# Six gate tiles of a decoder layer's last stage computed earlier and kept in memory

**Profiler page.** The page is one execution under the profiler, slowest core; times in us unless marked ns, Lnnn a source line. Parts: engine busy times, 40 slices in busy tenths (PEclk is TensorE's granted clock), DMA queues, the critical chain, the costliest instruction groups (busy, mean ns, idle before and its releaser), DMA issues. The chain is left out here.

```text
span 1495.2 us, 30737 instructions; the slowest of 8 cores (1477.5 to 1495.2 us)
## 1 busy us (share of the span) xinstructions
PE 1252.0 (84%) x12456; PEld 896.7 (60%) x12456; DVE 711.8 (48%) x1424; ACT 541.6 (36%) x1125; POOL 368.4 (25%) x696
## 2 busy tenths in 40 slices
PE   4789999999999869947998945687777776899898
PEld 3545555777777657524665634566665665777672
DVE  4546662323524448654663756666566673322111
ACT  4444444111111037533543635655545552211000
POOL 2010000644338212103300003554335343100000
PEclk9999999999999979987999967998889988999999
DMA  8111111534353354548521012444333332526520
GB/s 232 45 28 32 32 46 44 130 96 119 95 159 92 100 171 117 160 103 209 120 56 38 1 46 58 84 94 81 77 77 89 69 69 50 146 88 197 186 74 30
DMA packets 222969, 139.81 MB, mean 94 GB/s; under 512 B 133562, under 2 KB 205809, under 8 KB 221835
## 3 DMA queue, kind: packets, MB, share of 16 engines
q1 hardware_dynamic: 219566, 131.25, 33.7%
q0 software_dynamic: 2896, 5.88, 1.3%
q10 hardware_dynamic: 368, 0.72, 0.2%
HBM read 103.28 MB, written 34.53 MB: 92 GB/s over the span
## 5 line engine op out<-in xcount | busy, mean ns | idle before, releaser
L467 PE MATMUL z_acc<-hT,z_wg 128*128 128x412 f32 (+1 forms) x464 | 167.6, 520 | 8.4 <-DVE z_xa L691 8.4
L467 PEld LDWEIGHTS z_acc<-hT,z_wg 128*128 128x128 f32 x464 | 89.4, 195 | 81.5 <-issue 81.5
L1699 PE MATMUL a_S<-ha 97*128 97x512 f32 (+1 forms) x128 | 69.9, 634 | 10.9 <-DMA ha<-qT 10.9
L3112 DVE TENSOR_SCALAR r_St<-r_SO,r_wc 128x64 f32<-128x64 f32 x128 | 36.2, 283 | 83.3 <-PE r_SO L2722 78.1
L2579 POOL TENSOR_TENSOR r_fine_xt<-r_fine_xt,r_fine_p 64x14 f32<-64x14 f32 (+6 forms) x224 | 70.9, 317 | 17.6
L2577 POOL TENSOR_TENSOR r_fine_p<-r_fine_xt,r_fine_g 64x14 f32<-64x14 f32 (+6 forms) x224 | 70.6, 315 | 17.5
L623 PE MATMUL z_acc<-hT,z_wg 128*128 128x265 f32 x320 | 73.7, 388 | 0.7 <-DMA z_wg<-in_w_in 0.7
L623 PEld LDWEIGHTS z_acc<-hT,z_wg 128*128 128x128 f32 x320 | 60.4, 190 | 12.3 <-DMA z_wg<-in_w_in 1.1
L1411 PE MATMUL p_zq<-pw_wz,hT 128*128 128x160 f32 (+2 forms) x272 | 54.4, 358 | 15.2 <-PEq L84 15.2
L1803 DVE TENSOR_REDUCE a_mx<-a_S 128x1 f32<-128x512 f32 x64 | 42.9, 674 | 35.8 <-PE a_S L1699 27.0
L837 ACT ACTIVATE z_st<-z_acc 128x304 f32<-128x304 f32 (+3 forms) x36 | 14.8, 416 | 123.1 <-PE z_acc L623 68.5
(11 more groups left out here) (598 smaller groups left out, 2910.8 us busy)
## 6 DMA issues: line engine op xcount, KB each, us to landing
z_wg<-in_w_in SPq DMA_DIRECT2D x18, 1024.0 KB, 6.8
ra<-zT SPq DMA_DIRECT2D x32, 256.5 KB, 3.5
kT<-p_qkT SPq DMA_DIRECT2D x16, 384.0 KB, 3.7
mg<-in_w_in SPq DMA_DIRECT2D x6, 1024.0 KB
mw<-in_w_in SPq DMA_DIRECT2D x5, 1024.0 KB, 5.4
z_wg<-in_w_in SPq DMA_DIRECT2D x9, 512.0 KB, 4.4
v_d<-p_vb SPq DMA_DIRECT2D x16, 256.0 KB, 3.3
a_vh<-v_d SPq DMA_DIRECT2D x8, 512.0 KB, 7.2
```

Of the source, the lines that this page charges most:

```text
L467: last = nc.tensor.matmul(acc[c][:, 0:tn], wt[:, u, k], hT[:, k, t0:t0 + tn], start=(k == 0), stop=(k == KD - 1))
L1699: last = nc.tensor.matmul(S[:, x, 0:cols], qh[:, h % 3, r * P:(r + 1) * P], kh[:, h % 3, x * W:x * W + cols], start=True, stop=not diag)
```

**Timings so far.**

| | us |
|---|---|
| runs (median of three) | 1499.25 (1496.09, 1499.25, 1568.51) |
| the profiled execution | 1496.97 |
| its span on the slowest core, core 3 | 1495.2 |
| spans of all cores | 1477.5 to 1495.2 |
| TensorE busy | 1252.0 (84%) |
| VectorE, ScalarE, GpSimd busy | 711.8, 541.6, 368.4 |
| TensorE idle before the transpose of the sample's maxima | 7.55 |
| TensorE idle in the first RWKV steps, gap by gap | 2.21, 1.78, 2.29, 1.82, 3.94 |

**Task.**

```python
h = rms_norm(x, p['norm_g'])
z = h @ p['w_in']
a_x, a_g, b_s, b_g, c_q, c_kv, c_pe, c_g, gate_logits = jnp.split(z, IN_SPLITS, axis=-1)
...
o_a = a_y * jax.nn.silu(a_g)              # RG-LRU
...
o_b = b_y * jax.nn.silu(b_g)              # RWKV-7
...
o_c = attend(q, ckv, c_pe) * jax.nn.silu(c_g)
g_a, g_b, g_c = jnp.split(jax.nn.sigmoid(gate_logits), N_BRANCH, axis=-1)
merged = g_a * (o_a @ p['w_oa']) + g_b * (o_b @ p['w_ob']) + g_c * (o_c @ p['w_oc'])
y = x + merged @ p['w_out']
```

**Patch.** Tiles 18 to 23 (units 9 to 11) have their gates computed before the last stage, and the tanh of each is kept: four in a new buffer `kg`, two at the end of the attention heads' buffer. Their 24 weight rows (3.1 MB) and `h_own` (1.1 MB) are loaded in prompt attention, into `mg` and `mw`, behind RWKV's own early loads. Tiles 18 and 19 are computed before the sample's maxima are transposed, tile 20 after its last product, and tiles 21 to 23 in RWKV's start and its steps -2 and -1, on the banks `SO`. The last stage loads and multiplies only the projections of these units. RWKV's load of `h_own` is gone, and its load of unit 0's weights waits until the six tiles are done.

```diff
+KEPT = 6
+KEPT0 = NT - KEPT
+LATER_UNITS = len(MERGE_UNITS) - KEPT // 2
...
 class Merge:
...
+        self.kept = [kg.take(i * GTOK, GTOK) if i < 4 else heads.t.take(3 * (OWN + T) - (KEPT - i) * GTOK, GTOK) for i in range(KEPT)]
+        self.kept_rows = [self.wg[1], mw.take(0, KD + 4, 2 * P)]
...
+    def load_kept(self, eng, A, h_d):
+
+        w_d = A["w_in"][0].rearrange("(k p) n -> p k n", p=P)
+        for i in range(0, KD, 4):
+            eng.dma_start(self.own[:, i:i + 4], h_d[:, i:i + 4]).then_inc(self.kept_in, 16)
+        for half, units in enumerate((((0, 8), (8, 12)), ((4, 12), (0, 4)))):
...
+                eng.dma_start(self.kept_rows[half][:, lo:hi], w_d[:, rows, c0:c0 + 2 * P]).then_inc(self.kept_in, 16)
+
+    def keep(self, pe, bank, i, k0=0, k1=KD):
+
+        for q in range(k0, k1):
+            half, row = divmod(i // 2 * KD + q, KD + 4)
+            last = self.nc.tensor.matmul(bank[:, 0:GTOK], self.kept_rows[half][:, row, i % 2 * P:(i % 2 + 1) * P], self.own[:, q], start=(q == 0), stop=(q == KD - 1))
+        if k1 == KD:
+            last.then_inc(self.kept_pe, 1)
+
+    def keep_out(self, act, bank, i):
+
+        act.wait_ge(self.kept_pe, i + 1)
+        self.nc.scalar.activation(self.kept[i], bank[:, 0:GTOK], ACT.Tanh, scale=0.5).then_inc(self.kept_a, 1)
...
     def load(self, eng, A, w):
         r, n = MERGE_UNITS[w]
+        if w >= LATER_UNITS:
+            load_projections(eng, A, self.wg[w % 2], BRANCHES[r], n, self.w_in[w % 2])
+            return
...
# prompt attention, SyncE, after the second last pass
                         ahead.load(sp, A)
+                        merge.load_kept(sp, A, h_d)
...
# sample attention, TensorE
+                pe.wait_ge(merge.kept_in, 16 * 6)
+                pe.wait_ge(ct_copied, NG)
+                merge.keep(pe, tc_flat, 0)
+                pe.wait_ge(squared, NK - 2)
+                merge.keep(pe, kn[0], 1)
                 pe.wait_ge(mx_ready, NG)
...
                 last.then_inc(pair_done, 1)
+                pe.wait_ge(merge.kept_a, 1)
+                merge.keep(pe, tc_flat, 2)
...
# sample attention, ScalarE
                 root(NG - 1)
+                merge.keep_out(act, tc_flat, 0)
+                merge.keep_out(act, kn[0], 1)
...
                 f(th[:], cg[:], ACT.Tanh, scale=0.5).then_inc(th_ready, 1)
+                merge.keep_out(act, tc_flat, 2)
...
# RWKV, TensorE
                 tr(R[:, 0:40], prow[:], ident[0:40, 0:40]).then_inc(par_pe, 1)
+                merge.keep(pe, SO[0], 3, 0, 4)
                 pe.wait_ge(prep, NPREP)
...
+                kept_at = {("lo", -2): (3, 4, 8), ("sq", -2): (4, 0, 4), ("nb", -1): (4, 4, 8), ("lo", -1): (5, 0, 8)}
+
+                def keep(stage, s):
+
+                    if (stage, s) in kept_at:
+                        i, k0, k1 = kept_at[stage, s]
+                        if i == 5:
+                            pe.wait_ge(merge.kept_a, 4)
+                        merge.keep(pe, SO[(i + 1) % 2], i, k0, k1)
...
# last stage, TensorE and ScalarE
                 for t in range(TAIL_TILES, NT):
-                    gate(t)
+                    if t < KEPT0:
+                        gate(t)
                     project(t)
...
-                for t in range(TAIL_TILES, NT):
+                for t in range(TAIL_TILES, KEPT0):
                     merge.gated(act, bank[2 * t % 8], t)
```

More of the change, by code:

```diff
@@ L1588, in _, with prompt_attention_phase @@
                       (copy_heads(v, scale_v, 1, 1, tB_v), 3), (low_rank, 0))
-def prompt_attention_phase(nc, A, O, ident, masks, zT, qT, kT, v_d, ocT, early, tables, ahead, heads):
+def prompt_attention_phase(nc, A, O, ident, masks, zT, qT, kT, v_d, ocT, early, tables, ahead, heads, merge, h_d):
     identb, causal = masks
@@ L1617, in prompt_attention_phase @@
         cg = p.sb("cg", [P, PASSES, OWN])
-        th = p.sb("th", [P, PASSES, OWN])
+        th = merge.t.take(0, PASSES, OWN)
         gate = p.sb("gate", [P, P])
@@ L1796, in _ @@
                         act.wait_ge(cg_in, 16)
-                        nc.scalar.activation(th[:], cg[:], ACT.Tanh, scale=0.5).then_inc(th_ready, 1)
+                        nc.scalar.activation(th, cg[:], ACT.Tanh, scale=0.5).then_inc(th_ready, 1)
             @block.vector
@@ L1848, in _ @@
                         v.wait_ge(th_ready, 1)
-                        nc.vector.scalar_tensor_tensor(out=cg[:], in0=th[:], scalar=1.0, in1=cg[:], op0=ALU.add, op1=ALU.mult).then_inc(cg_ready, 1)
+                        nc.vector.scalar_tensor_tensor(out=cg[:], in0=th, scalar=1.0, in1=cg[:], op0=ALU.add, op1=ALU.mult).then_inc(cg_ready, 1)
                 output(BODIES - 2)
@@ L1930, in prepare, with sample_attention_phase @@
         g.tensor_tensor(self.kr[:, 0:NK, R2:ROPE], kc[:, :, R2:ROPE], ks[:, :, 0:R2], ALU.add).then_inc(self.kr_ready, 1)
-def sample_attention_phase(nc, A, ident, ocT, early, mw):
+def sample_attention_phase(nc, A, ident, ocT, early, merge):
     with Phase(nc, "s") as p:
@@ L1957, in sample_attention_phase @@
         tc = p.ps("tc", [P, 4, P])
+        tc_flat = tc[:].rearrange("p q c -> p (q c)")
         tk = p.ps("tk", [P, P])
@@ L2223, in load_unit, with load_projections, __init__ @@
     eng.dma_start(u[:, KD:], A[("w_oa", "w_ob", "w_oc")[k]][0].rearrange("(k p) n -> p k n", p=P)[:, :, n * 2 * P:(n + 1) * 2 * P]).then_inc(projections, 16)
+def load_projections(eng, A, u, k, n, projections):
+    eng.dma_start(u[:, KD:], A[("w_oa", "w_ob", "w_oc")[k]][0].rearrange("(k p) n -> p k n", p=P)[:, :, n * 2 * P:(n + 1) * 2 * P]).then_inc(projections, 16)
 class Merge:
-    def __init__(self, nc, ctx, mw, h_own):
+    def __init__(self, nc, ctx, mw, h_own, kg, heads):
         self.nc, self.mw, self.h_own = nc, mw, h_own
+        sem = lambda n: ctx.enter_context(nc.semaphore(f"mg_{n}"))
         self.t = Shared(nc, ctx, "mg", 4 * GTOK + 2 * GTOK + KD * GTOK + 8 * GTOK + (KD + 4) * 2 * P)
@@ L2239, in __init__ @@
         self.own = h_own.take(0, KD, OWN + TS)
-        sem = lambda n: ctx.enter_context(nc.semaphore(f"mg_{n}"))
+        self.kept = [kg.take(i * GTOK, GTOK) if i < 4 else heads.t.take(3 * (OWN + T) - (KEPT - i) * GTOK, GTOK) for i in range(KEPT)]
+        self.kept_rows = [self.wg[1], mw.take(0, KD + 4, 2 * P)]
+        self.kept_in, self.kept_pe, self.kept_a = sem("kept_in"), sem("kept_pe"), sem("kept_a")
         self.g_in, self.w_in, self.o_in = ([sem(f"{n}{i}") for i in range(2)] for n in ("g", "w", "o_in"))
         self.gate_pe, self.proj_pe, self.g_a, self.s_v, self.m_v = (sem(n) for n in ("gpe", "ppe", "ga", "sv", "mv"))
+    def load_kept(self, eng, A, h_d):
[3 more added lines that the diff above has]
+        for half, units in enumerate((((0, 8), (8, 12)), ((4, 12), (0, 4)))):
+            for lo, hi in units:
+                at = 12 * half + lo
+                w, rows = KEPT0 // 2 + (at // KD if hi - lo == 8 else 1), slice(0, KD)
+                if hi - lo == 4:
+                    rows = slice(4 * half, 4 * half + 4)
+                if half and hi - lo == 8:
+                    w = KEPT0 // 2 + 2
+                r, n = MERGE_UNITS[w]
+                c0 = GATE0 + BRANCHES[r] * D + n * 2 * P
+                eng.dma_start(self.kept_rows[half][:, lo:hi], w_d[:, rows, c0:c0 + 2 * P]).then_inc(self.kept_in, 16)
[8 more added lines that the diff above has]
+        self.nc.scalar.activation(self.kept[i], bank[:, 0:GTOK], ACT.Tanh, scale=0.5).then_inc(self.kept_a, 1)
     def inputs(self, eng, branches, r):
@@ L2288, in merged @@
         m = self.macc[:, 2 * n + c]
-        v.wait_ge(self.g_a, t + 1)
+        if t < KEPT0:
+            v.wait_ge(self.g_a, t + 1)
         v.wait_ge(self.proj_pe, t + 1)
-        self.nc.vector.scalar_tensor_tensor(out=m if r == 0 else self.pr[:, t % 2], in0=self.sg[:, t % 4], scalar=1.0, in1=bank[:, 0:GTOK],
+        self.nc.vector.scalar_tensor_tensor(out=m if r == 0 else self.pr[:, t % 2], in0=self.sg[:, t % 4] if t < KEPT0 else self.kept[t - KEPT0], scalar=1.0, in1=bank[:, 0:GTOK],
                                             op0=ALU.add, op1=ALU.mult).then_inc(self.s_v, 1)
@@ L2505, in projection_rows @@
                     sp.dma_start(unit[:, KD + 2 * i:KD + 2 * i + 2], A["w_oa"][0].rearrange("(k p) n -> p k n", p=P)[:, rows, 0:2 * P]).then_inc(mw.loaded, 16)
-                def own_rows(i):
-                    rows = slice(2 * i, 2 * i + 2)
-                    sp.dma_start(h_own.take(0, KD, OWN + TS)[:, rows], h_d[:, rows]).then_inc(h_own.loaded, 16)
                 def step(s, late, out, prev, ch, mid, cur, nxt, fut):
@@ L2528, in step @@
                         inputs(*after)
+                    if nxt and nxt[0] == 4:
+                        sp.wait_ge(merge.kept_pe, KEPT)
                     if nxt and 4 <= nxt[0] < 8:
@@ L2532, in step @@
                         projection_rows(nxt[0] - 8)
-                    if nxt and 10 <= nxt[0] < 14:
-                        own_rows(nxt[0] - 10)
                     if s == 15:
```

(25 more changed lines are left out.)

**Forecast.** TensorE was taken to bound the kernel where the change acts: 1499.25 - 21.4 + 1.3 + 0.5 + 1.5 = about 1481 us, lowered to 1480 because earlier close runs took 1496.09 and 1499.25; range 1472 to 1489 us.

**Effect.** Faster: a run takes 1.3% less time than it did.

| | before | after |
|---|---|---|
| median of the runs, us | 1499.52 (1496.09 to 1568.51, 4 runs) | 1477.36 (1466.52 to 1487.66, 4 runs) |
| the profiled execution, slowest core, us | 1495.2 (core 3) | 1485.9 (core 4) |
| ratio after to before | | 0.9865, 95% interval 0.9820 to 0.9911 |

The kernel is 1.35 per cent faster, about 20 us. The median lies inside the predicted range of 1472 to 1489 us, but the gain is not made as the prediction had it. Both traces cover eight cores, so a stage is best compared by its mean.

What follows compares the result with a forecast made beforehand.

Steps and rivals of the forecast that it cites:

- The last stage: Last stage, where TensorE runs without a break: six gate tiles of 3.56 us leave, taking 21.4 us off the path.
- new waiting for the last units' projections: Last stage's tail: projections take 3.56 us per unit while 0.5 MB took 4.4 us to land; 1 to 2 us.
- Run under the last attention pass and cost nothing: Prompt attention's last pass: early loads of 4.2 MB run there, where TensorE is the limit, at no cost.
- The tile behind the last sample product: End of sample attention: one tile after the last product ends near 885.0 us, with tanh near 885.4; about 1.3 us.
- The gaps of RWKV's start: Gaps chained to VectorE and ScalarE should hold the other three tiles, in halves and one whole; 0.5 us for all.
- What was feared most: From 860 us on: filled gaps lower TensorE's clock; 3 per cent over 630 us costs 19 us, giving 1500 us.
- Nothing for RWKV's steps: RWKV's steps: the prediction's sum had no term for any change in their time.
- First stage, no term: First stage, start to preparation, code unchanged: the prediction's sum had no term for it.

**Why the prediction was right in its sum and wrong in several of its steps.**

The prediction gave 1480 us, with 1472 to 1489 as the range, and 1477.36 us was measured. The forecast had one large term, six gate tiles off the last stage, and small costs against it; it held that nothing else would move.

- **The last stage: right, its waiting mis-sized.** Six gate tiles of 3.56 us, 21.4 us, were to leave it, with 1 to 2 us of new waiting for the last units' projections, so 19.9 us net. The stretch fell from 82.2 to 62.3 us, by 19.9 us. This is the main cause of the measured gain: the output product starts that much earlier behind the stage's own start. The new waiting was smaller than the 1.5 us of the sum, 0.4 to 0.9 us on three cores and none that shows on the other five, 0.3 us on the mean, as the half megabyte of projections landed in 3.3 to 4.3 us, mostly under the 4.4 us taken from another load. That the net came out to the tenth is chance: the rest was lost to 7.2 us at half clock in the stage in place of 5.5, and to an older wait for weights that grew from 4.6 to 4.8 us. With two tiles kept in place of six the stretch fell by 7.7 us.
- **"Run under the last attention pass and cost nothing": wrong, 3.3 us.** The 4.2 MB are issued only when the second last pass has been stored, at 796 us, and are still being issued at 807 us, while the products end at 809 us (one core's times). The stage's last store, of 128 KB, comes behind them and took 3.6 to 6.7 us to land in place of 1.8 to 2.0, and the barrier waits for it: 7.0 us from attention's last product to the next stage, 3.7 us before. With 2.1 MB loaded in the same place it was 3.7 us again.
- **The tile behind the last sample product: right in kind, mis-sized.** One gate tile was put behind the sample's last product, ahead of RWKV, at a cost of 1.3 us; the stretch from the maxima to RWKV grew by 3.0 us, by 0.4 to 5.2 us core by core. Where the granted clock stayed at 2.4 GHz the tile took 3.8 us and the stage ended 0.4 us later; on core 6, granted 1.2 GHz for part of it, 6.4 us. The 3.56 us of the estimate were a tile's time at full clock, in a stretch that had been at half for 10 of its 17 us.
- **The gaps of RWKV's start: right that they hold the tiles, wrong in sign.** The other three tiles, in gaps of RWKV's start, were to cost 0.5 us; the stretch became 1.7 us shorter, since TensorE went from half clock throughout (22 us of 22.1) to full clock. With the same gaps filled by useless products in the kernel before, it also became 1.7 us shorter, and the steps behind it took 457.7 us against 457.0. By the Trainium skill, TensorE: Matmul & The Clock Gate, "The HAM clock gate", the gate depends on how busy TensorE has lately been, and switches between 1.2 and 2.4 GHz; the trace agrees in that stretch, with 0.50 granted before and 1.00 after, for 10.0 and 17.1 us of busy TensorE. What was feared most, a lower clock from the filled gaps on, at 19 us, did not come on the whole: RWKV's steps had 73 us at half clock in place of 86. Right behind the filled gaps it did, in small: from the first gram product to step 2 the four kernels with a filled start had 20 to 27 us at half clock and took 31.4 to 33.0 us, the four without 14 to 17 us and 30.3 to 31.3 us.
- **Nothing for RWKV's steps: wrong, 12.8 us.** The sum had no term for them, as none of their instructions changed. They fell from 457.0 to 444.2 us, and the reason is neither the gates nor the loads but where the code stands: 193 instructions more stand ahead of the steps, and TensorE's instructions arrive in pieces of 256. With only 193 useless instructions added to the kernel before, in a gap that was idle, the steps took 433.1 us; with 64 more in the changed kernel, so that the code stands again as before, they took 454.7 us. All 980 pauses of over 0.3 us inside runs of like products, in eight kernels on eight cores, stand at the same place of a piece and ended 1.1 to 1.8 us after a 16 KB packet of instructions had landed. Such pauses took 26.2 us of a core's steps in the kernel before, 17.8 in the changed one, 13.7 in the kernel before with the 193 useless ones, and 21.2 in the changed one with 64 more. TensorE's whole idle time in the steps was 90.6, 84.3, 80.3 and 85.9 us, its time at half clock 86, 73, 54 and 99 us. So between the kernel before and the same with the useless instructions about 10 of the 23.9 us are idle time, and the rest goes with the clock; between the changed kernel and the one with 64 more it is 1.6 of 10.5 us. That the pauses also bring the lower clock fits, as both roughly move together here, but is not shown by itself.
- **First stage, no term: 7.0 us of chance.** Two of eight cores were held at 0.81 of the clock for 160 us of it, and took some 25 us longer to preparation; the code there is the same. All six kernels of the experiments, which leave that stage alone, showed it too, on two to six cores: the kernel before with 193 useless instructions on two (553 and 559 us for the stretch to preparation, 525 to 535 us on the rest).

Put together, 19.9 us came from the planned place, 14.5 us from RWKV and 0.7 us from small differences; 7.0 us were given back by the early load, the late tile and the sample stage, and 7.0 more by chance: some 21 us on the mean of the cores. That the forecast total came out close is the luck of an unseen gain and unseen costs of like size. The median too owes its place to that chance. Of the four runs two took 1487.21 and 1487.66 us, and the trace of the latter shows the low clock of the first stage on its slowest core; the other two took 1466.52 and 1467.5 us, some 31 us less than the three close runs of before and below the predicted range.

What stays open: why the changed kernel's steps take 444.2 us (439.6 with `h_own` loaded again) and the kernel before with the same shift 433.1 us. Its pauses are 4.1 us longer and its time at half clock 19 us longer, 7 us of that between the first gram product and step 2, where every kernel with a filled start has more of it. The other 12 us have no reason here. Nor did a run separate what the pauses cost by themselves from what they cost through the clock, and each stretch rests on one profiled execution per kernel, in which single cores of one kernel differ by 7 to 23 us in the steps.

**What to carry to other kernels.**

Compare every stage of both traces on all cores, even those that the change leaves alone: a sum that comes out can hide a gain and losses that nobody planned. Before a gain in untouched code is put down to the change, shift that code alone, with as many useless instructions in an idle gap, and shift it by a whole piece as a counter-test. A large load issued late in a stage delays that stage's last store and with it the barrier; issue it earlier, or count what is left of the stage.

**What the runs showed of the hardware.**

- TensorE's instructions come in pieces of 16 KB (100 packets, 1.64 MB, for 25,749 instructions), and at a fixed place of a piece TensorE can stand still inside a run of 64x64 products, which otherwise follow each other every 20 ns or so. All 980 such pauses of over 0.3 us stand ahead of instruction 187 or 188 of 256, counted from the kernel's first, and ended 1.1 to 1.8 us after a packet had landed. Most take 0.4 to 2.4 us, single ones up to 6.1 us. They show at the same products on nearly all cores, at 13 to 21 of the 64 edges in these steps. By the Trainium skill, Runtime: NRT & Kernel Launch, "Instruction fetch mechanics", crossing such a boundary is mostly hidden. For two thirds of these edges or more that agrees with the traces; in dense runs of small products it does not, and the measurement decides.
- Where the code stands is worth up to 23.9 us of 479.1 us in this RWKV stage, 1 per cent of the kernel (0.9899, 0.9844 to 0.9953), for 2.6 us of useless work in an idle gap.
- A 128 KB store issued behind 4.2 MB of loads on the same queue landed in 3.6 to 6.7 us in place of 1.8 to 2.0 us; behind 2.1 MB, in 1.8 to 1.9 us.
- Idle stretches cost twice: with TensorE busy for 10.0 of 22.1 us it was granted half clock throughout, with 17.1 of 20.4 us the full clock, and the stretch became shorter although it held 48 more matmuls.
- The clock was also held at 0.81 of full speed, between its two levels, for 160 us at a time in the first stage, on two of eight cores of the changed kernel's profiled execution and on none of the kernel before.
